# A hybrid retention and mLSTM inference step on eight cores: the first pair's order, the gate scans, the key and value ring and the retention outputs are moved

## The diff under test

There are four parts.

1. In the first pair, ACT makes the second pair's first squares and the decay tables after chunk 3 and no longer between chunks 2 and 3. DVE makes the next pair's mean right after the first weighing of values, and splits the weights 6 and 7 after `normalise`.
2. The two scans over the gate rows leave the last pair and run in the own block's DVE stream after the split of piece 2; ACT's copies of them, and DVE's `rows_of_others`, move one step back (to step n = 1), with a wait for the scans.
3. The ring of keys and values gets a fourth slot, in memory that mLSTM's weighed queries use later (these now wait until the last tile has been multiplied), and in each step the loads of two tiles are issued ahead of the load of the weight piece, where they were behind it.
4. Retention's output product runs one piece later (13 + 2h), with everything behind it (square, mean, variance at 14 + 2h, normalise at 15 + 2h). The flip now stands right behind the piece's own product, goes to the bank of the output product, and the next output product waits for ACT's copy of the flip instead of the normalise. The waits of scores for that copy are gone.

The diff, cut to its core:

```diff
-                if c == 2:
+                if c == CHUNKS - 1:
                     square(1, (0,))
                     act.wait_ge(const_loaded, 16 * 5)
...
                 weigh_values(0)
+                if p == 0:
+                    average(1)
                 sum_quarters(POINTS * p)
...
-                if p == PAIRS - 1:
-                    scan_gates()
                 rotate(1)
                 weigh_values(1)
-                if p == 0:
-                    split_weights(6)
-                    split_weights(7)
-                average(p + 1)
+                if p:
+                    average(p + 1)
...
                 normalise(p + 1)
+                if p == 0:
+                    split_weights(6)
+                    split_weights(7)
...
-    RING, AHEAD, KV_RING, V_RING = 5, 2, 3, 2
+    RING, AHEAD, KV_RING, V_RING = 5, 2, 4, 2
...
+        keys_late = shared[:, 24 * OWN:24 * OWN + W]
+        values_late = shared[:, 24 * OWN + W:24 * OWN + W + HEADS * AUG].rearrange("p (h e) -> p h e", h=HEADS)
...
             for n in range(RING, len(PIECES)):
+                if 0 <= n - RING - STATES < PAIRS - 1:
+                    for i in (KV_RING + 2 * (n - RING - STATES), KV_RING + 2 * (n - RING - STATES) + 1):
+                        if i < TILES:
+                            load_kv(i)
                 load_piece(n)
...
-                if 0 <= n - RING - STATES < PAIRS - 1:
-                    for i in (KV_RING + 2 * (n - RING - STATES), KV_RING + 2 * (n - RING - STATES) + 1):
-                        if i < TILES:
-                            load_kv(i)
...
                 act.wait_ge(flipped, h + 1)
-                act.activation(o[:, h, :], sc[:, 1, 0:OWN], ACT.Copy).then_inc(taken, 1)
+                act.activation(o[:, h, :], acc[:, 2, 0:OWN], ACT.Copy).then_inc(taken, 1)
...
                 if n == 1:
+                    act.wait_ge(scanned, 2)
+                    act.activation(moved[F0, :], grows[G:G + 32, 2:OTHER + 2], ACT.Copy)
+                    act.activation(moved[B0, :], grows[G + 32:2 * G, 0:OTHER], ACT.Copy).then_inc(row_act, 1)
...
                     soften()
...
                 if h:
-                    pe.wait_ge(normed, h)
+                    pe.wait_ge(taken, h)
...
+                if n >= RET + 7 and n % 2 == 1 and n < RET + 7 + 2 * HEADS:
+                    flip((n - RET - 7) // 2)
                 if kind == "rq" or (kind in ("rk", "mk") and n > RET and n <= ML):
                     exchange(n - 1)
...
-                    if n == RET + 4 + 2 * h:
+                    if n == RET + 5 + 2 * h:
                         retention(h)
...
-                    if n == RET + 6 + 2 * h:
-                        flip(h)
...
                 dve.wait_ge(conv_fin, 2 * h + 2)
+                dve.wait_ge(kv_done, VIRTUAL)
...
+                    if n == RET + 6 + 2 * h:
                         mean_of(h)
-                    if n == RET + 6 + 2 * h:
+                    if n == RET + 7 + 2 * h:
                         normalise(h)
...
                 if n == 0:
+                    dve.wait_ge(zeroed, 4)
+                    scan_gates()
+                if n == 1:
                     rows_of_others()
...
-                    if n == RET + 5 + 2 * h:
+                    if n == RET + 6 + 2 * h:
                         variance_of(h)
```

More of the change, by code:

```diff
@@ L253, in other_tokens @@
             "grows_zeroed", "rows_ready", "rows_loaded", "mask_loaded"))
-        soft_step, rows_step, rows_done, scanned, aug_ready = (m.sem(n) for n in (
-            "soft_step", "rows_step", "rows_done", "scanned", "aug_ready"))
+        soft_step, rows_step, rows_done, aug_ready = (m.sem(n) for n in (
+            "soft_step", "rows_step", "rows_done", "aug_ready"))
         w_hi, w_lo, wg_hi, wg_lo = (m.sem(n) for n in ("w_hi", "w_lo", "wg_hi", "wg_lo"))
@@ L986, in own_mixer @@
         col = m.sb("col", [G, 9])
-        zero = m.sb("zero", [G, 1])
+        wide_zero = m.sb("zero", [P, 1])
+        zero = wide_zero[0:G, :]
         alpha = m.sb("alpha", [P, G])
-        keys = m.sb("keys", [P, KV_RING, W])
-        values = m.sb("values", [P, KV_RING, HEADS, AUG])
+        keys_ring = m.sb("keys", [P, KV_RING - 1, W])
+        values_ring = m.sb("values", [P, KV_RING - 1, HEADS, AUG])
         vw = m.sb("vw", [P, V_RING, HEADS, AUG])
@@ L1072, in own_mixer, with keys_of, values_of @@
         EARLY, MID, TABLES, LATE = 4, 3, 4, 2
-        def rank(n):
-            return sum(PIECES[j][0] == PIECES[n][0] for j in range(n))
+        def keys_of(i):
+            return keys_ring[:, i % KV_RING, :] if i % KV_RING < KV_RING - 1 else keys_late
+        def values_of(i):
+            return values_ring[:, i % KV_RING, :, :] if i % KV_RING < KV_RING - 1 else values_late
         def rope_rank(n):
@@ L1137, in load_kv @@
                     sp.wait_ge(kv_done, i - KV_RING + 1)
-                sp.dma_start(keys[:, i % KV_RING, :], s["kml"][i]).then_inc(kv_loaded[i % KV_RING], 16)
-                sp.dma_start(values[:, i % KV_RING, :, :].rearrange("p h e -> p (h e)"), s["vml"][i]
+                sp.dma_start(keys_of(i), s["kml"][i]).then_inc(kv_loaded[i % KV_RING], 16)
+                sp.dma_start(values_of(i).rearrange("p h e -> p (h e)"), s["vml"][i]
                              ).then_inc(kv_loaded[i % KV_RING], 16)
@@ L1317, in _ @@
             split_weights(1)
[L1318 to L1321, removed]
             act.wait_ge(gate_done, 1)
@@ L1418, in sum_state @@
                     for h in range(HEADS):
-                        last = pe.matmul(num[:, h // 2, h % 2 * AUG:(h % 2 + 1) * AUG], keys[:, i % KV_RING, h * HD:(h + 1) * HD],
+                        last = pe.matmul(num[:, h // 2, h % 2 * AUG:(h % 2 + 1) * AUG], keys_of(i)[:, h * HD:(h + 1) * HD],
                                          vw[:, v % V_RING, h, :], start=(first and h % 2 == 0), stop=final, skip_group_check=True)
@@ L1432, in score @@
                         pe.wait_ge(weighed, STILES * u + (1 if i == 2 else 0) if i != 1 else STILES * (u - 1) + 2)
-                    if i == 1 and u >= 2:
-                        pe.wait_ge(taken, u - 1)
                 else:
@@ L1483, in flip @@
                 pe.wait_ge(normed, u + 1)
-                if u < HEADS:
-                    bank = sc[:, 1, :]
-                    pe.wait_ge(weighed, STILES * (u + 1) + 2)
-                else:
-                    bank = acc[:, 2, :]
-                    if u > HEADS:
-                        pe.wait_ge(o_ready, u - HEADS)
+                bank = acc[:, 2, :]
+                if u == HEADS:
+                    pe.wait_ge(taken, HEADS)
+                if u > HEADS:
+                    pe.wait_ge(o_ready, u - HEADS)
                 for c in range(STILES):
@@ L1549, in scan, with scan_gates @@
                 step(dve.tensor_tensor_scan(dst, src, zero[:, 0:1].to_broadcast([G, OWN]), initial, op, ALU.add))
+            def scan_gates():
+                for rows, cols in ((slice(G, G + 32), slice(OTHER, 0, -1)), (slice(G + 32, 2 * G), slice(1, OTHER + 1))):
+                    dve.tensor_tensor_scan(grows[rows, cols], grows[rows, cols], wide_zero[rows, 0:1].to_broadcast([32, OTHER]), 0.0,
+                                           ALU.add, ALU.add).then_inc(scanned, 1)
             def rows_of_others():
```

18 lines of the change are left out of this document (6 added, 12 removed).

## The computation

```
h = rms_norm(x, norm1_g) * (1 + sc1) + sh1
proj = h @ w_in
...
sc = einsum('bhtd,bhsd->bhts', qi, ki) * intra                    # retention
o  = einsum('bhts,bhse->bhte', sc, vi) + einsum('bhtd,bhde->bhte', qi, s) * inter
s_new = s * chunk_decay + einsum('bhsd,bhse->bhde', ki * to_end, vi)
...
ret_y = group_norm(o_f + flip(o_b)) * silu(rg)
...
mqk = silu(centred_conv(mqk, conv_w))                             # mLSTM: the same form,
h = num / maximum(abs(den), exp(-m_t))                            # with gates li, lf that are summed along the tokens
...
x = x + g1 * (concat(ret_y, ml_y) @ w_out)
x = x + g2 * (square(relu(rms_norm(x, norm2_g) * (1 + sc2) + sh2) @ w_ff1) @ w_ff2)
```

## Baseline

| | |
|---|---|
| Runs | 988.11 and 982.76 us, median 985.43 |
| Profiled execution | 986.97 us; span of its slowest core (7) 984.7 us |
| Other cores | 961.7 to 982.1 us |
| PE busy | 862.6 us of the span (88%) |
| DVE busy | 568.3 us (58%) |
| ACT busy | 366.9 us (37%) |
| HBM traffic | 127 GB/s over the span |

### One profiled run, no edit

How to read it: one execution, slowest core, us unless ns; L and a number is a source line. 1 busy time by engine, 2 the same in 40 slices (tenths; PEclk the granted TensorE clock), 3 DMA queues, 4 the chain that set the end, 5 groups by cost and what they waited for, 6 DMA issues and landing times. The chain is left out here.

```text
span 984.7 us, 13397 instructions; the slowest of 8 cores (961.7 to 984.7 us)
## 1 busy us (share of the span) xinstructions
PE 862.6 (88%) x5198; PEld 772.4 (78%) x5198; DVE 568.3 (58%) x1151; ACT 366.9 (37%) x628; POOL 20.9 (2%) x28
## 2 busy tenths in 40 slices
PE   1656899999999999975896998999888999999995
PEld 1545789898989888864676776778688999999995
DVE  4757636464546555566575555666565666853342
ACT  1552523232423324224552222334254464533330
POOL 1000000000000000000000000000000000000000
PEclk9967999999999999986988777799988999999998
DMA  8965231415141413214778331243072776555431
GB/s 249 307 182 145 61 107 34 135 44 135 33 135 44 129 40 107 68 38 138 231 173 234 96 104 41 75 146 109 1 263 86 224 250 189 152 171 152 155 99 50
DMA packets 60878, 126.34 MB, mean 128 GB/s; under 512 B 8264, under 2 KB 33608, under 8 KB 60176
## 3 DMA queue, kind: packets, MB, share of 16 engines
q1 hardware_dynamic: 60592, 125.38, 42.7%
q10 hardware_dynamic: 224, 0.12, 0.0%
HBM read 115.17 MB, written 10.17 MB: 127 GB/s over the span
## 5 line engine op out<-in xcount | busy, mean ns | idle before, releaser
L123 PE MATMUL oth_acc<-oth_w,oth_hT 128*128 128x512 f32 x336 | 135.0, 402 | 0.0
L124 PE MATMUL oth_acc<-oth_w,oth_hT 128*128 128x512 f32 x336 | 134.8, 401 | 0.0
L125 PE MATMUL oth_acc<-oth_w,oth_hT 128*128 128x512 f32 x336 | 134.6, 401 | 0.0
L123 PE MATMUL mlp_acc<-mlp_yT,mlp_w 128*128 128x294 f32 x320 | 99.0, 309 | 7.3 <-DVE mlp_yT L2154 5.4
L124 PE MATMUL mlp_acc<-mlp_yT,mlp_w 128*128 128x294 f32 x320 | 97.1, 303 | 0.0
L125 PE MATMUL mlp_acc<-mlp_yT,mlp_w 128*128 128x294 f32 x320 | 97.0, 303 | 0.0
L123 PE MATMUL mlp_acc<-mlp_fT,mlp_w 128*128 128x294 f32 x256 | 77.0, 301 | 0.0
L125 PEld LDWEIGHTS oth_acc<-oth_w,oth_hT 128*128 128x128 f32 x336 | 64.5, 192 | 15.3
L124 PE MATMUL mlp_acc<-mlp_fT,mlp_w 128*128 128x294 f32 x256 | 76.3, 298 | 0.0
L125 PE MATMUL mlp_acc<-mlp_fT,mlp_w 128*128 128x294 f32 x256 | 76.1, 297 | 0.0
L123 PEld LDWEIGHTS oth_acc<-oth_w,oth_hT 128*128 128x128 f32 x336 | 64.9, 193 | 14.3
(11 more groups left out here) (292 smaller groups left out, 1888.7 us busy)
## 6 DMA issues: line engine op xcount, KB each, us to landing
first_raw<-in_w_ff SPq DMA_DIRECT2D x32, 512.0 KB, 3.7
mlp_raw<-in_w_ff SPq DMA_DIRECT2D x32, 512.0 KB, 3.7
oth_ada<-in_w_ada SPq DMA_DIRECT2D x96, 128.0 KB, 2.2
mix_w_raw<-in_w_heads SPq DMA_DIRECT2D x24, 512.0 KB, 3.8
oth_stage<-in_w_ada SPq DMA_DIRECT2D x8, 1024.0 KB, 12.9
x<-in_x_other SPq DMA_DIRECT2D x6, 1040.0 KB, 9.3
oth_w_raw<-in_w_in SPq DMA_DIRECT2D x8, 512.0 KB, 13.4
oth_w_raw<-in_w_in SPq DMA_DIRECT2D x4, 1024.0 KB
```

Of the source, the lines that this page charges most:

```text
L123: pe.matmul(acc, left(1, k), right(0, k), start=(first and k == 0), stop=False)
L124: pe.matmul(acc, left(0, k), right(1, k), start=False, stop=False)
L125: last = pe.matmul(acc, left(0, k), right(0, k), start=False, stop=(final and k == n - 1))
```

## On the chip

Change in run time: -3.2%.

The changed kernel took 953.95 us in the median against 984.79 before, a ratio of 0.9675 (95% interval 0.9652 to 0.9699): 31 us faster, two thirds of the forecast 46.6. The profiled execution went from 986.97 to 957.13, where 940 was forecast. Runs in which a die was disturbed are left out of all ratios. What an edit to the changed kernel costs or brings is that ratio less 0.9675; the changed kernel was not run again beside them. A hundredth is 9.8 us, and a difference between two ratios is uncertain by 4 to 5 us.

The account below looks back on a forecast made before the run. PE's waits and the slow clock behind them, on core 7 which ended last, were taken as the bound. Terms -10.5 - 7.9 + 1.0 - 10.5 - 18.7 = -46.6 from 986.97 gave 940 us; 8-in-10 range 922 to 966.

Parts of the forecast that it names:

- what would show it: Signs listed for the changed trace: which PE waits vanish or appear, and retention's stretch near 85 us at clock 0.9.
- Part 1: First pair: chunk 3 readied before squares and tables, next mean made earlier; -10.5 us, between -2.5 and -12.
- Part 2: Last pair: scans taken out, so PE's 5.65 us wait for the mean behind them goes; -7.9 us, at least -5.6.
- Part 3: Own block: scans there make a 4.1 us wait ahead of piece 4, replacing piece 5's 3.16; +1.0 us, -3 to +7.
- Part 4: Keys and values: fourth slot removes the 6.25 us wait for tile 3, 1.5 of waits kept; -10.5 us, -3 to -13.
- the second rival: Transfers of keys, values and weights fill the queue, moving tile 3's wait to tiles 5 to 7; 948 us, chance 0.08.
- Part 5: Retention's output products one piece later: four waits for weighed scores go, clock mostly recovers; -18.7 us, -7.7 to -27.
- one slow stretch of four would stay: Retention on the slowest core: of four slow-clock stretches one was left in, costing 5.5 us.
- for the rest: Retention: 2 us in all allowed for new waits other than the flips, such as weighed values behind more DVE work.
- The first rival: Clock still falls in each retention product, as small flip and value waits replace the old; -7.7 there, 951 us, chance 0.18.
- The other cores lose less in retention but start lower, so they stay below: Whole kernel: cores other than core 7 gain less in retention but still end before it; no size given.
- two gains for every wait: Everywhere on PE: a removed wait saves its own length and also the slow-clock stretch behind it.

## Afterwards

### Why the prediction came out as it did

- **Direction and mechanisms** held: no wait for the second pair's mean or for the one behind the scans, none for weighed scores, a wait of 4.35 to 4.47 ahead of piece 4 and none ahead of piece 5 on every core, and none for tile 3, as listed under what would show it. The size did not: 17 us of the forecast gain are missing in the profiled execution (957 against 940), 7 on core 7 itself and 10 from core 7 to core 4.
- **Part 1**, -10.5: measured -9.3 in the mean of the cores, -13.4 on core 7, 9 by the run without it. **Part 2**, -7.9: measured -8.1.
- **Part 3**, +1.0: +0.4 on core 7, the core that the sum was made for, but +4.0 in the mean. Core 7 paid 3.16 us for piece 5 before, so the new wait replaced one; on cores 0, 3, 4 and 6, where less was paid, the head grew by 4.3 to 8.8. The term was right for one core and was taken for all.
- **Part 4**, -10.5: mis-sized. Measured -5.5 in the mean and -2.3 on core 7; 6.5 by the run without it. The failed step is the 1.5 us of waits that were kept for tiles 6 and 7: 2.7 to 6.5 are left in that stretch, as 1.5 MB of gate rows stand ahead of these tiles in the queue. This is the second rival, partly; it named the transfers, not which of them.
- **Part 5**, -18.7: -19.2 on core 7; its stretch of 103.7 us became 84.6 at a clock of 0.91 (85 at 0.9 forecast). That one slow stretch of four would stay was a guess, and in part luck: it stands behind the wait for the last tile's values, which the forecast had among 2 us "for the rest", and on cores 3 and 5 none stays, on core 6 a short one. In the mean the part brings -12.9, since the other cores had fewer slow stretches to lose, and mLSTM gives back 1.8. The first rival's -7.7 isn't derived: with all four slow stretches kept, the part's own terms give 73 + 6 + 21.8 = 101, or -2.9.
- **"The other cores lose less in retention but start lower, so they stay below"** is the step that failed most, by 10 us. Core 7 came down to 945.1, 7 above its forecast span of 938; cores 4 and 5, 10 and 3 us lower before, gained 20 and 27 and ended last. A sum for the slowest core holds only as long as that core stays the slowest; the others' own gains had to be summed too.
- **Left out altogether**: the MLP block, +3.4, and the end, +5.6, from the core that was last before to the one that is last now, and the five middle pairs, +1.2. No term covered them, since the change doesn't touch them. mLSTM's +1.0 on the same path is part 5's own doing.
- **The first rival, and the rule from the Trainium skill** ("TensorE: Matmul & The Clock Gate", "A second HAM failure mode: psum-queue depth-cycling") that short idling as the banks go round swings the clock: the hand-offs of the bank between product, flip and copy did not keep it low. Three of the four output products of cores 4 and 7 run without a fall, and the third head's did too when its wait was taken away (0.71 to 1.00 above). That agrees with the rule where it speaks of idling, and shows that the banks' change alone doesn't do it.
- **What a wait costs** is less regular than the forecast's two gains for every wait. A wait of 0.96 us lowered the clock before, while in the changed kernel core 7's PE waits 1.87 ahead of an mLSTM flip at 612.70 and goes on at 1.00:

```profile
615.00:630.00 15.00, 15.00 (x106) 13.56 (x106) 9.45 (x29) 6.87 (x21) 0.85 (x1) 1.00 0.33 101
```

Even the same wait at the same place differs. Ten of the kernels here have the third head's wait, 1.94 to 1.95 us on each of their 80 cores. Over the 12 us from its end the granted clock is 0.50 to 0.57 on 54 of these, 0.86 to 0.88 on 16 and 1.00 on 10. What decides between them stays open; no run here tells it.

### What to carry to other kernels

Price a wait with the slow stretch that may follow it: here 1.95 us of waiting cost 5 in the mean of the cores, between 2 and 8 on single ones, and in retention 6 us of waits brought 10 of slow clock. When a transfer is late, look at what stands ahead of it in the queue and when that is needed, before adding buffers. And sum the stages for every core, not only for the slowest: when that one gains most, another ends last.

### What the runs showed of the hardware

The end of the kernel got longer on some cores: from PE's last product to the span's end it takes 9.1 to 9.6 us on cores 2, 3, 6 and 7 of the changed kernel and 13.4 to 15.0 on cores 0, 1, 4 and 5. The stores take longer there. DMA issues of the changed kernel, core 2 and core 4:

```profile
out_y<-mlp_x SPq DMA_DIRECT2D x8, 147.0 KB, 3.3
...
out_y<-mlp_x SPq DMA_DIRECT2D x8, 147.0 KB, 6.8
```

Cores 0 and 1 ended their products within 1.4 us of each other, 4 and 5 within 0.1; 2 and 3 were 7 apart. Over all 14 kernels' 112 cores the end takes 14.4 us where the neighbour (0 and 1, 2 and 3, 4 and 5, 6 and 7 are neighbours) ended its products within 1.5 us (14 cores, 12.4 to 15.7), 11.8 at 1.5 to 3, and 9.3 beyond 5 (66 cores). Nearness to any other core makes little difference: 9.1 to 9.6 whatever the distance, leaving out cores whose neighbour was within 3 us. That points to something on the way out that two neighbours share and one core alone doesn't fill. It was only observed, not tried. Its price in these runs is up to about 5 us at the last stores of a kernel that brings neighbours into step.
